# FFN openings of an encoder step: the second tile pair begins with its two products that need no token sums

## The diff under test

In the four openings pair 1 now issues A11, A12, S1, S4, S2, on TensorE and in the order in which weights are split. The wait for the parked results of the plain pair (`parked_read`) moves with A12. ScalarE splits A11 before the high part of t1, parks between S1 and S4, and makes the high parts of t2 to t4 between S4 and S2. VectorE splits A11 first, and `group_sums(2)` is cut in two: t1 after A11, the other sums after the split of S4.

```diff
+OPENING = ("A11", "A12", "S1", "S4", "S2")
...
-            order += [("up", p, 1, role) for role in ("A11", "S1", "A12", "S4", "S2")]
+            order += [("up", p, 1, role) for role in OPENING]
...
-        order += [("up", p, int(opens(p)), role) for role in ("A11", "S1", "A12", "S4", "S2")]
+        order += [("up", p, int(opens(p)), role) for role in (OPENING if opens(p) else ("A11", "S1", "A12", "S4", "S2"))]
...
                 make_hi(l, ("up", p, 1, "A11"))
-                make_hi(l, ("up", p, 1, "S1"))
                 for j in range(4):
                     first_square(j)
+                make_hi(l, ("up", p, 1, "A12"))
+                make_hi(l, ("up", p, 1, "S1"))
                 park(l, p, WHOLE_BANKS)
                 bulk_hi(l, 0, 1, t2_made, t2_hi_set)
-                make_hi(l, ("up", p, 1, "A12"))
                 copy_s1(l, p, 1, 0, True)
...
             def up_open(l, p):
+                make_hi(l, ("up", p, 1, "A11"))
                 if p == PHASES:
                     group_hi(l, 2, t1_made, 0, t1_hi_set)
-                make_hi(l, ("up", p, 1, "A11"))
+                make_hi(l, ("up", p, 1, "A12"))
+                make_hi(l, ("up", p, 1, "S1"))
+                park(l, p, WHOLE_BANKS)
+                count_whole()
+                make_hi(l, ("up", p, 1, "S4"))
                 if p == PHASES:
                     group_hi(l, 2, t2_made, 1, t2_hi_set)
                     group_hi(l, 2, t4_made, slice(2, 4), t34_hi_set)
-                for role in ("S1", "A12", "S4", "S2"):
-                    make_hi(l, ("up", p, 1, role))
-                park(l, p, WHOLE_BANKS)
-                count_whole()
+                make_hi(l, ("up", p, 1, "S2"))
                 if not opens_all(l, p):
                     root(l, N_UP2 if p else N_UP1)
                 copy_s1(l, p, 1, 0)
...
                 make_lo(l, ("up", p, 1, "A11"))
+                make_lo(l, ("up", p, 1, "A12"))
                 make_lo(l, ("up", p, 1, "S1"))
...
-                make_lo(l, ("up", p, 1, "A12"))
                 make_lo(l, ("up", p, 1, "S4"))
...
-            def group_sums(l, group):
+            def group_first_sum(l, group):      # t1 of the group
...
+            def group_other_sums(l, group):     # t3, t2 and t4 of the group
...
-                begin = [("up", p, 1, role) for role in ("A11", "S1", "A12", "S4", "S2")]
-                for i, unit in enumerate(begin):
-                    if not opens_all(l, p):
-                        make_lo(l, unit)
-                    if p == PHASES and i in (0, 1, 3):
-                        group_lo(l, 2, min(i, 2))
+                if not opens_all(l, p):
+                    make_lo(l, ("up", p, 1, "A11"))
+                    if p == PHASES:
+                        group_first_sum(l, 2)
+                    make_lo(l, ("up", p, 1, "A12"))
+                    make_lo(l, ("up", p, 1, "S1"))
+                    if p == PHASES:
+                        group_lo(l, 2, 0)
+                    make_lo(l, ("up", p, 1, "S4"))
+                    if p == PHASES:
+                        group_other_sums(l, 2)
+                        group_lo(l, 2, 1)
+                    make_lo(l, ("up", p, 1, "S2"))
+                    if p == PHASES:
+                        group_lo(l, 2, 2)
...
                         output_gained_lo(l, 7)
-                        group_sums(l, 2)
...
                 p1(l, p, 1)
-                p5(l, p, 1, ready=(t1_set, lambda k: t_count(which, k)))
                 pe.wait_ge(parked_read, nth(parked_read, l, which + 1))
                 p2(l, p, 1)
+                p5(l, p, 1, ready=(t1_set, lambda k: t_count(which, k)))
                 p3(l, p, 1)
                 p6(l, p, 1, ready=(t2_set, lambda k: t_count(which, k)))
```

More of the change, by code:

```diff
@@ L1364, in _ @@
             every_tile = range(KD // 2)
-            def group_sums(l, group):
+            def group_first_sum(l, group):
+                first, last = GROUPS_OF_SUMS[group]
+                tiles, count, size = slice(first, last + 1), t_count(1, last), last + 1 - first
+                dve.wait_ge(b_set, nth(b_set, l, count))
+                nc.vector.tensor_tensor(t_sum[:, 0, tiles, :], b_first[:, tiles, HALF:T], b_first[:, tiles, 0:HALF], ALU.subtract).then_inc(t1_made, size)
+            def group_other_sums(l, group):
                 first, last = GROUPS_OF_SUMS[group]
@@ L1371, in group_sums @@
                 dve.wait_ge(b_set, nth(b_set, l, count))
-                nc.vector.tensor_tensor(t_sum[:, 0, tiles, :], b_first[:, tiles, HALF:T], b_first[:, tiles, 0:HALF], ALU.subtract).then_inc(t1_made, size)
                 for kk in range(first, last + 1):
@@ L1696, in _ @@
                     if j in (2, 4):
-                        group_sums(l, j // 4)
+                        group_first_sum(l, j // 4)
+                        group_other_sums(l, j // 4)
                     if m < KD // 2 - 1:
```

## The computation

```python
def rmsnorm(x, g):
    xf = x.astype(F32)
    y = xf * lax.rsqrt(jnp.mean(xf * xf, axis=-1, keepdims=True) + EPS)
    return (y * g.astype(F32)).astype(x.dtype)

def half_ffn(x, g, w_gu, w_down):
    gate, up = jnp.split(rmsnorm(x, g) @ w_gu, 2, axis=-1)
    return x + FFN_RESIDUAL * ((jax.nn.silu(gate) * up) @ w_down)
# x: 544 x 1024, w_gu: 1024 x 5632, w_down: 2816 x 1024
...
    for l in range(DEPTH):
        xp = half_ffn(xp, ffn1_norm[l], ffn1_w_gu[l], ffn1_w_down[l])
        ...
        xp, sp = token_mix(xp, pos_p, None, *mix_w)
        ...
        xp = half_ffn(xp, ffn2_norm[l], ffn2_w_gu[l], ffn2_w_down[l])
```

## The kernel as it stood

| what | value |
|---|---|
| time, median of 3 (lowest to highest) | 2091.43 us (2089.35 to 2092.0) |
| the profiled execution | 2088.55 us, span 2086.7 us |
| TensorE busy | 2027.3 us (97%) |
| VectorE busy | 1474.1 us (71%) |
| ScalarE busy | 975.6 us (47%) |
| GpSimd busy | 567.4 us (27%) |
| TensorE waits for `w_lo` of VectorE | 10.7 us in 4 waits, longest 4.1 us |
| TensorE waits for `t_lo` of VectorE | 1.5 us in 1 wait |
| TensorE waits for `p` of ScalarE | 0.3 us in 1 wait |

### Its profile

The page is one execution under the profiler, slowest core; times in us unless marked ns, Lnnn a source line. Parts: engine busy times, 40 slices in busy tenths (PEclk is TensorE's granted clock), DMA queues, the critical chain, the costliest instruction groups (busy, mean ns, idle before and its releaser), DMA issues. The chain is left out here.

```text
span 2086.7 us, 42589 instructions
## 1 busy us (share of the span) xinstructions
PE 2027.3 (97%) x15834; PEld 1935.9 (93%) x15834; DVE 1474.1 (71%) x2559; ACT 975.6 (47%) x2046; POOL 567.4 (27%) x473
## 2 busy tenths in 40 slices
PE   7999999999999899999999999999999999999997
PEld 7999999997679899999989999999966789999997
DVE  7984996454756995697789659855456589848963
ACT  6551554324654653354455325533246455515542
POOL 2320440212333440232134024213033333203411
PEclk9999999999999999999999999999999999999998
DMA  3233224432001224223322422335310012332231
GB/s 140 101 132 110 92 97 155 149 136 94 1 22 37 83 100 165 72 101 128 115 81 101 152 72 101 136 117 202 109 37 6 27 41 101 131 122 92 101 142 64
DMA packets 58869, 206.88 MB, mean 99 GB/s; under 512 B 6808, under 2 KB 8728, under 8 KB 58200
## 3 DMA queue, kind: packets, MB, share of 16 engines
q1 hardware_dynamic: 51840, 186.80, 24.7%
q10 hardware_dynamic: 6884, 18.10, 2.3%
HBM read 198.06 MB, written 7.41 MB: 98 GB/s over the span
## 5 line engine op out<-in xcount | busy, mean ns | idle before, releaser
L1259 DVE SCALAR_TENSOR_TENSOR w_lo<-raw,w_hi 128x512 fp32r<-128x512 f32 (+2 forms) x306 | 338.8, 1111 | 181.7 <-ACT w_hi L718 181.0
L718 ACT ACTIVATE w_hi<-raw 128x512 fp32r<-128x512 f32 (+2 forms) x306 | 222.9, 733 | 291.1 <-PE banks L1744 258.4
L1768 PE MATMUL banks<-xg_hi,w_hi 128*128 128x272 f32 x1008 | 292.1, 290 | 15.0 <-DVE w_lo L1259 10.7
L1185 POOL TENSOR_TENSOR w_sum<-raw 128x512 f32<-128x512 f32 x84 | 119.4, 1421 | 668.2 <-PE banks L1768 359.7
L1768 PE MATMUL banks<-xg_hi,w_lo 128*128 128x272 f32 x1008 | 292.6, 290 | 0.0
L1768 PE MATMUL banks<-xg_lo,w_hi 128*128 128x272 f32 x1008 | 290.9, 289 | 0.0
L1768 PEld LDWEIGHTS banks<-xg_hi,w_hi 128*128 128x128 f32 x1008 | 190.4, 189 | 17.7 <-DVE w_lo L1259 15.2
L1768 PE MATMUL banks<-t_hi,v_hi 128*128 128x272 f32 x672 | 194.8, 290 | 6.2 <-DVE up L1443 3.6
L1768 PE MATMUL banks<-t_hi,w_hi 128*128 128x272 f32 x672 | 194.8, 290 | 1.5 <-DVE t_lo L1288 1.5
L1768 PE MATMUL banks<-t_hi,w_lo 128*128 128x272 f32 x672 | 195.2, 290 | 0.0
L1768 PE MATMUL banks<-t_lo,w_hi 128*128 128x272 f32 x672 | 194.3, 289 | 0.0
(11 more groups left out here) (233 smaller groups left out, 5337.2 us busy)
## 6 DMA issues: line engine op xcount, KB each, us to landing
raw<-w_stream SPq DMA_DIRECT2D x352, 512.0 KB, 3.6
mla_quv<-w_mla ACTq DMA_DIRECT2D x2, 2048.0 KB, 13.0
bias<-bias_in ACTq DMA_DIRECT2D x2, 1698.5 KB, 7.9
x<-x_in ACTq DMA_DIRECT2D x4, 272.0 KB, 7.1
x<-x_in SPq DMA_DIRECT2D x4, 272.0 KB, 7.7
av_out<-vt ACTq DMA_DIRECT2D x2, 544.0 KB, 2.8
ak_out<-ak ACTq DMA_DIRECT2D x2, 544.0 KB, 4.2
ckv_out<-ckv ACTq DMA_DIRECT2D x2, 544.0 KB, 3.4
```

Source lines behind the costliest of these rows:

```text
L718: nc.scalar.activation(hi, from_, ACT.Copy).then_inc(hi_split, 1)
L1185: done = nc.gpsimd.tensor_tensor(total, a21, a22, ALU.add)
L1259: nc.vector.scalar_tensor_tensor(lo, from_, 1.0, hi.bitcast(f32), ALU.mult, ALU.subtract).then_inc(lo_split, 1)
L1768: done = mm(banks[:, bank, 0:HALF], w[:, wk], v[k], start=fresh and k == 0 and step == 0, stop=k == KD // 2 - 1 and step == 2, skip_group_ ...
```

## Timing with the edit

New time over old: 1.0018, so close to no change.

The changed kernel took 2093.70 us (median of 20 runs, 2091.92 to 2096.28) against 2089.51 us of the kernel before, measured beside it (20 runs, 2088.48 to 2092.69). The ratio is 1.0018, with a 95% interval of 1.0012 to 1.0025: some 3.8 us slower (the medians differ by 4.2 us). The profiled execution took 2091.92 us, the shortest of the twenty, with a span of 2090.1 us against 2086.7 us before.

A forecast was written before the change was run, and what follows sets the result against it. TensorE sets the time nearly everywhere, but idles in the openings after the attention. Terms of +1.5 (layer 0 after attention), +0.5 (layer 1 after attention) and +0.5 (layer 1, first FFN) gave about +2.5, to 2094.0 us; range 2089.5 to 2099.0, 8 in 10.

The forecast's parts named there:

- The way and the wait behind it: Whole kernel: slower by about 2.5 us, because S4 after the attention waits for ScalarE's copy of the S1 product.
- That ScalarE's copy, not A11, sets S4's start: Opening after attention, layer 0: S4 already began at 691.49, right behind the copy's end at 691.44, so A11's head start ends there.
- The openings after the attention: Forecast losses of +1.5 us in layer 0 and +0.5 us in layer 1, though A11 starts about 3.7 us earlier.
- S4's delay: After attention, layer 0: S4 at 692.3 to 693.3, 1 to 2 us later than before, behind ScalarE's longer queue.
- the fall of the clock: After the attention: the long wait before S4 may lower the granted clock there; no size given.
- The first opening should not move: Opening at the kernel's start: held by its sums of t2, so no change in time.
- The first FFN of layer 1: Opening of layer 1's first FFN: +0.5 us, as A12 ahead of S1 no longer hides the copy of S1's product.

## Looking back

### Why the prediction was right, and which terms it mis-sized

The prediction was 2094.0 us with a range of 2089.5 to 2099.0; measured were 2093.70 us. It forecast about +2.5 us against the kernel before, and the ratio of 1.0018 says +3.8 us. The way and the wait behind it were right; that the two times agree to 0.3 us is luck. The forecast was added to 2091.43 us, a median of three runs of the kernel before, which took 2089.51 us when it was timed beside the changed one, and the change was forecast about as much too small. Of the four openings, the two of the first FFN were off by -1.7 and +2.3 us, and these errors nearly cancel.

**The main cause.** After the attention, A11 starts 4.06 and 4.42 us earlier (counted from the start of the sum of squares), since VectorE splits it ahead of the token sums. But S4, the fourth product, accumulates on the S1 product, which ScalarE must first copy out, and ScalarE now copies at the end of a longer queue: the late sums t2 to t4, the split of S2, the table load and the root. Two waits of 4.90 us for that copy and two of 1.57 us for the parked results replace waits of 3.71 and 4.05 us for A11. That costs twice in layer 0: S4 starts 1.11 us later than before (12.33 against 11.22 us), and behind the long wait the granted clock is at 1.2 GHz, so that S4 and S2 take 5.61 us instead of 3.13. With the table load and root alone taken out of that queue, into 2.48 us in which ScalarE idled, the waits before S4 fell from 4.90 to 2.87 us, both openings after the attention went from +1.85 and +0.73 us to -0.24 us each, and the kernel took 2091.06 us instead of 2093.70. With these openings put back as they were, and the change kept in the first FFN of each layer, it took 2089.42 us, as before: by the medians, the loss sits after the attention.

**That ScalarE's copy, not A11, sets S4's start: right for the changed kernel.** The prediction read this off the kernel before, where it holds by a hair: A12's last matmul began at 691.25 and S4's first at 691.49, 0.24 us behind it instead of the usual 0.13, so the copy held it up by only 0.1 us. For the changed kernel it put S4, on the time line of before, 1 to 2 us later, at 692.3 to 693.3; the changed kernel began that opening 1.94 us earlier, and with that added S4's 690.66 is 692.60. The end of t4's high part, estimated at 689 to 690, is 689.4 by the same account, and from there to the copy's end ScalarE took 3.12 us, where 3.2 were forecast.

**The openings after the attention: right in sign, nearly in size, but made up otherwise.** Forecast were +1.5 and +0.5 us; the traces show +1.85 and +0.73. The prediction took S4's delay for the whole loss and named the fall of the clock without a price. In layer 0 the delay was 1.11 us and the low clock, from S4 to the end of S2, another 2.48 us: 3.59 us at the next A11. Of these, 1.74 us came back by A22 of pair 2; a wait of 1.30 us for VectorE's product with the gate, which the kernel before has in between, is not there in the changed one. That the unpriced clock and the unforeseen gain nearly cancel is luck. An estimate from the rows: at the full clock the next A11 would have come at 15.46 us (12.33 + 3.13), and in the three openings in which it came at 15.47 to 15.50 us, of kernels that differ from the changed one only in the place of the root, A22 came 0.24 us earlier than before. So most of this loss seems to hang on the clock behind the wait; no run holds the clock up to show it.

**The first opening should not move: wrong, it gained 1.74 us.** The prediction took VectorE's chain to t2's low part as fixed, and did not see what GpSimd does to it. The kernel before, VectorE and GpSimd in the first opening (timeline):

```profile
30.45 2.40 DVE L1259 SCALAR_TENSOR_TENSOR w_lo<-w_sum,w_hi 128x512 fp32r<-128x512 f32 x2
32.77 2.37 DVE L1288 SCALAR_TENSOR_TENSOR t_lo<-t_sum,t_hi 128x1088 fp32r<-128x1088 f32 x1
...
30.84 1.45 POOL L1185 TENSOR_TENSOR w_sum<-raw 128x512 f32<-128x512 f32 x1 [7.28 <-PE banks L1768]
32.46 1.52 POOL L1187 TENSOR_TENSOR w_sum<-w_sum,raw 128x512 f32<-128x512 f32 x1 [0.17 <-POOL w_sum L1185]
```

The changed kernel, the same:

```profile
30.32 1.29 DVE L1262 SCALAR_TENSOR_TENSOR w_lo<-w_sum,w_hi 128x512 fp32r<-128x512 f32 x2 [0.27 <-ACT w_hi L719]
31.53 1.29 DVE L1291 SCALAR_TENSOR_TENSOR t_lo<-t_sum,t_hi 128x1088 fp32r<-128x1088 f32 x1
...
32.13 1.84 POOL L1188 TENSOR_TENSOR w_sum<-raw 128x512 f32<-128x512 f32 x1 [8.78 <-PE banks L1786]
```

With S1 one product later, the place for the next pair's S1 also comes free later, GpSimd begins its sum at 32.13 instead of 30.84 us, and VectorE's three operations before it run undisturbed: 1.29 us each group instead of 2.40 and 2.37. The wait of 1.54 us for `t_lo` before S2 is gone (a wait of 0.49 us for the copy of the S1 product came before S4), and a later wait for squares of ScalarE fell from 1.66 to 0.66 us. With the old order of the products put back, the first opening took as long as before (+0.02 us). The Trainium skill, page "SBUF — State Buffer", section "SBUF: two separate sides", says that GpSimd and certain VectorE operations take turns on one pair of ports, each holding it for a whole instruction. The trace agrees: the two stretched groups end 0.56 and 1.16 us after the GpSimd sum that they overlap, about the time that their last operation takes undisturbed (0.68 and 1.29 us).

**The first FFN of layer 1: the term was mis-sized.** The prediction had 0.5 us for A12 no longer hiding the copy of S1's product. That wait is there, 0.49 us, but the opening lost 2.76 us. Stretches of the changed kernel behind its wait for A11 (us, TensorE busy, granted clock):

```profile
1057.00:1060.00 3.00, 1.12 (x6) 1.00 0.00 0
1060.00:1061.00 1.00, 0.82 (x6) 1.00 0.00 0
1061.00:1062.00 1.00, 1.00 (x8) 0.75 0.00 0
1062.00:1064.00 2.00, 2.00 (x10) 0.50 0.00 0
1064.00:1065.00 1.00, 1.00 (x7) 0.54 0.00 0
```

The kernel before, in the same stretch:

```profile
1062.00:1064.00 2.00, 2.00 (x18) 1.00 0.00 0
```

Both kernels idle 2.06 to 2.07 us ahead of that A11; the clock fell after it in one profiled execution and not in the other. With the change in the first FFN alone, an execution at the full clock lost 1.25 us here; with the old order of the products and the clock fallen, 1.27 us. So of the 2.76 us, 1.25 are the product order's (0.65 of them up to S4, the rest in small gaps behind it: ScalarE's split of the next A11 starts 0.94 us later, behind the copy), and the remainder goes with the fall of the clock. Of the eight kernels that were traced, the clock was low there in all six whose opening after the attention of layer 0 differs from that of before, and at its full level in the two that keep it; one execution of each does not show that this is the change's doing.

**What stays open.** The new order of the products with early sums was as slow as the whole change, 2094.62 us, and late sums with the old order slower still, 2097.26 us. So the loss is no sum of an order's share and a sums' share: in the first case A11's old wait, the low clock and the exposed copy hold S4, in the second GpSimd's sums stretch VectorE's t3 from 0.91 to 2.96 us. And the kernel with the table load and root moved into ScalarE's idle time, whose openings after the attention are no slower than before by its trace, still measures 1.0009 (1.0000 to 1.0018). This interval overlaps that of the changed kernel (1.0012 to 1.0025). Its traced execution, at 2089.07 us, is 2 us shorter than its median, and its four openings together lose 0.54 us; what the longer executions lose, and where, no trace shows. How much of it is the first FFN of layer 1, and how much of each of these losses the clock of one execution, was not separated.

### What to carry to other kernels

A wait that is taken away early in a chain is worth only what the next wait leaves: follow the engine that produces the operand of the next accumulation, and count what else stands ahead of it in that engine's order. Here 2 us of table load and root, moved a few lines up into idle time, decided between +1.85 and -0.24 us in an opening. Moving the copies to the very front (2095.53 us) only passed the wait on, to VectorE's low parts of S2 and of the next pair.

### What the runs showed that was not expected

- Two runs of one kernel differ with the mean granted clock: the changed kernel took 2091.92 us at 0.994 and 2096.28 us at 0.992. Part of this lies outside what was changed: in three of eight traced executions the clock fell in stretches far from any opening, which cost 1.5 to 3.0 us. An idle stretch of 2.06 us before A11 was followed by the low clock in one kernel and not in another.
- Using a weight sum one product later can speed up another engine: it held back GpSimd by 1.29 us, and VectorE's next operations took 1.29 us instead of 2.40.
- The table load took 1.28 us, began 0.02 us after the split ahead of it, and the root began 0.02 us after the load. The Trainium skill, page "ScalarE: Activation LUTs", section "What ACT_TABLE_LOAD costs", gives about 1283 ns for the load and adds a drain of about 1380 ns; the load agrees, and no such drain stands in these rows.
